# A hybrid attention, short-conv and expert layer: output weights split and out-projection begun inside the last attention pair, a shorter routing chain, and the first token tile in halves

**Trace summary.** How to read it: one execution, slowest core, us unless ns; L and a number is a source line. 1 busy time by engine, 2 the same in 40 slices (tenths; PEclk the granted TensorE clock), 3 DMA queues, 4 the chain that set the end, 5 groups by cost and what they waited for, 6 DMA issues and landing times. The chain is left out here.

```text
span 813.7 us, 13806 instructions
## 1 busy us (share of the span) xinstructions
PE 722.9 (89%) x4154; PEld 632.2 (78%) x4155; DVE 451.7 (56%) x663; ACT 311.9 (38%) x536; POOL 152.8 (19%) x188
## 2 busy tenths in 40 slices
PE   3899999799999999688999997789999999999940
PEld 2899996798898898676888866667778878777830
DVE  4521133844753925753532367658696676886415
ACT  5432221331433243332322213146675565665314
POOL 1130000020020020110000000113343333343323
PEclk9999999999999999758999997899999999999975
DMA  8612030100100100028453220358999779888238
GB/s 278 142 44 62 2 111 27 37 16 27 53 27 1 52 26 0 1 77 286 142 195 129 103 106 4 104 184 264 300 321 284 231 226 287 306 258 236 53 94 348
DMA packets 62090, 110.74 MB, mean 136 GB/s; under 512 B 21331, under 2 KB 37987, under 8 KB 62037
## 3 DMA queue, kind: packets, MB, share of 16 engines
q1 hardware_dynamic: 54420, 93.32, 33.5%
q0 software_dynamic: 7632, 16.93, 9.8%
HBM read 95.15 MB, written 27.00 MB: 150 GB/s over the span
## 5 line engine op out<-in xcount | busy, mean ns | idle before, releaser
L955 PE MATMUL banks<-b_xTh,b_wl 128*128 128x344 f32 x432 | 141.8, 328 | 5.3 <-DVE b_xTl L1315 4.9
L955 PE MATMUL banks<-b_xTh,b_wh 128*128 128x344 f32 x432 | 139.2, 322 | 0.0
L955 PE MATMUL banks<-b_xTl,b_wh 128*128 128x344 f32 x432 | 139.2, 322 | 0.0
L955 PE MATMUL banks<-b_eh,b_xgl 128*128 (+1 forms) x208 | 85.3, 410 | 6.5 <-DVE b_el L1593 5.0
L955 PEld LDWEIGHTS banks<-b_xTh,b_wl 128*128 128x128 f32 x432 | 82.3, 190 | 8.6 <-issue 8.0
L955 PE MATMUL banks<-b_eh,b_xgh 128*128 (+1 forms) x208 | 82.9, 399 | 0.0
L955 PE MATMUL banks<-b_el,b_xgh 128*128 (+1 forms) x208 | 82.9, 398 | 0.0
L955 PEld LDWEIGHTS banks<-b_xTl,b_wh 128*128 128x128 f32 x432 | 82.3, 191 | 0.0
L955 PEld LDWEIGHTS banks<-b_xTh,b_wh 128*128 128x128 f32 x432 | 82.2, 190 | 0.0
L635 POOL DMA_INDIRECT sum_rows<-b_mixedT,b_sum_i x25 | 47.1, 1884 | 137.5 <-DVE b_mixedT L1788 118.5
L709 ACT COPY b_hcb<-banks 128x344 f32<-128x344 f32 x36 | 16.0, 445 | 141.7 <-PE banks L955 141.7
(11 more groups left out here) (297 smaller groups left out, 1385.7 us busy)
## 6 DMA issues: line engine op xcount, KB each, us to landing
b_w_raw<-in_w_gate_dram SPq DMA_DIRECT2D x32, 512.0 KB, 6.9
b_w_raw<-in_w_up_dram SPq DMA_DIRECT2D x16, 512.0 KB, 7.9
b_junk<-in_w_up_dram SPq DMA_DIRECT2D x16, 512.0 KB, 5.8
b_gf<-in_w_down_dram SPq DMA_DIRECT2D x16, 512.0 KB, 5.7
b_mixedT<-in_w_down_dram SPq DMA_DIRECT2D x16, 512.0 KB, 7.1
b_w_raw<-in_w_in_dram SPq DMA_DIRECT2D x14, 512.0 KB, 3.7
b_w_raw<-in_w_out_dram SPq DMA_DIRECT2D x8, 512.0 KB, 3.3
b_x<-in_x_prompt_dram SPq DMA_DIRECT2D x8, 512.0 KB, 3.4
```

Of the source, the lines that this page charges most:

```text
L955: mm = pe.matmul(out, lhs[:, c, 0:n], rhs(c), start=c == 0 and x == 0, stop=c == chunks - 1 and x == 2)
```

**Old kernel.**

| what | value |
|---|---|
| median of 3 runs | 814.73 us (812.33 to 825.16) |
| the profiled execution, its time | 815.45 us |
| its span, first to last instruction | 813.7 us |
| mean granted TensorE clock | 0.948 |
| PE busy | 722.9 us (89%) |
| DVE busy | 451.7 us (56%) |
| ACT busy | 311.9 us (38%) |
| POOL busy | 152.8 us (19%) |
| HBM read, written | 95.15 MB, 27.00 MB |

**Task.**

```python
def sink_attention(q, k, v, valid, sinks):
    scores = jnp.einsum('...qkgd,...ckd->...kgqc', q, k).astype(jnp.float32) * (HEAD_DIM ** -0.5)
    scores = jnp.where(valid, scores, NEG_INF)
    sink = sinks.astype(jnp.float32).reshape(N_KV_HEADS, GQA_GROUP, 1, 1)
    m = jnp.maximum(scores.max(axis=-1, keepdims=True), sink)
    e = jnp.exp(scores - m)
    p = e / (e.sum(axis=-1, keepdims=True) + jnp.exp(sink - m))
    return jnp.einsum('...kgqc,...ckd->...qkgd', p.astype(v.dtype), v)
...
def hierarchical_moe(xt, w_group, b_group, w_fine, b_fine, w_gate, w_up, w_down):
    coarse = (xt @ w_group + b_group).astype(jnp.float32)
    g_sel = jnp.argmax(coarse, axis=-1)
    ...
    top_p, top_i = lax.top_k(jax.nn.softmax(fine_sel, axis=-1), TOP_K_FINE)
    ...
    hg = jnp.einsum('nd,edf->nef', xt, w_gate)
    hu = jnp.einsum('nd,edf->nef', xt, w_up)
    act = jax.nn.silu(hg) * hu * gates[:, :, None]
    return jnp.einsum('nef,efd->nd', act, w_down)
...
    xn = rmsnorm(x, norm1_g)
    proj = xn @ w_in
    ...
    z, new_u = causal_short_conv(gate_c * h, u_hist, conv_w)
    conv_out = gate_b * z
    mixed = jnp.concatenate([group_rmsnorm(attn, attn_out_g, N_HEADS),
                             group_rmsnorm(conv_out, conv_out_g, CONV_GROUPS)], axis=-1)
    x = x + mixed @ w_out
    xn2 = rmsnorm(x, norm2_g).reshape(n * t, D_MODEL)
    x = x + hierarchical_moe(xn2, ...).reshape(n, t, D_MODEL)
```

**Patch.** In the last attention pair, the eight chunks of the output weights get eight places (three weight buffers, four places in a region that is free after the input projection, and one buffer again); the loads of chunks 3 to 6 wait for the end of the input projection. ACT casts seven of them before it computes the last tile's exponentials. POOL subtracts four of the low parts, DVE the other four. TensorE turns the conv scales between the transposes and the weighted sum of the last tile. It runs the out-projection of tile 0 before it turns the last attention tile. The transposes of the last conv inputs move ahead into another bank, and there are other counts of idle products, whose results are not used.

In the routing, the one-tile calls of `first_of_max` fuse two operations, the prefix sum runs in a buffer with zeros in front of it (no copies, and no subtraction for the first tile), the ranks of tiles 6, 7 and 8 are computed in one call, and two splits of expert weights move behind the tables' inputs. The first gathered tile is transposed, cast, subtracted and multiplied in two halves. Eleven idle products stand behind the tables.

```diff
         PRIOR = CHUNKS + KC
+        LAST_OUT = KC - 1
+
+        def w_out_buf(c):
+
+            return w_out_in[:, c - WB, :] if WB <= c < LAST_OUT else w_raw[c % WB][:, :]
+
+        def w_raw_loads(b):
+
+            return arrived_in(CHUNKS + b) + 16 * (b == LAST_OUT % WB)
 
         def piece_buf(q):
...
 
-            for c in range(KC):
+            def load_w_out(c, arrived):
+                sp.dma_start(w_out_buf(c), w_out[0, c * P:(c + 1) * P, :]).then_inc(arrived, 16)
+
+            for c in range(WB):
                 sp.wait_ge(w_lo_ready, CHUNKS + c - WB + 1)
-                sp.dma_start(w_raw[c % WB][:, :], w_out[0, c * P:(c + 1) * P, :]).then_inc(w_arrived[c % WB], 16)
+                load_w_out(c, w_arrived[c])
+            sp.wait_ge(run_done, NB * CHUNKS)
+            for c in range(WB, LAST_OUT):
+                load_w_out(c, w_out_arrived[c - WB])
+            sp.wait_ge(w_out_lo_ready, LAST_OUT % WB + 1)
+            load_w_out(LAST_OUT, w_arrived[LAST_OUT % WB])
             sp.wait_ge(u_rows_ready, 1)
             sp.dma_start(new_conv_prompt[0, 0], u_rows[0:2, :]).then_inc(rows_stored, 16)
...
             sp.wait_ge(conv_ready, 2 * CC)
-            sp.wait_ge(atT_ready, TILES)
+            sp.wait_ge(pv_done, TILES)
             def load_x_again(t, k):
...
             pool.tensor_tensor(s_r[:, :], s_ms[:, :], exponent[0:NH, 0:NS], ALU.pow).then_inc(s_r_ready, 1)
-            with pool.Fori(0, CC) as i:
+            with pool.Fori(0, CC - 1) as i:
                 at_power(i * 2)
                 conv_power(i)
                 at_power(i * 2 + 1)
+
+            def w_out_lo(lo, hi):
+
+                for c in range(lo, hi):
+                    pool.wait_ge(w_hi_ready, CHUNKS + c + 1)
+                    pool.tensor_tensor(w_ol[:, c, :], w_out_buf(c), w_oh[:, c, :].bitcast(F32), ALU.subtract).then_inc(w_out_lo_ready, 1)
+
+            w_out_lo(0, AC // 2)
+            at_power(TILES - 2)
+            w_out_lo(AC // 2, AC)
+            conv_power(CC - 1)
+            at_power(TILES - 1)
             with pool.Fori(0, TILES) as t:
                 rsqrt(1, t, ms2_ready, eps2_added, rstd2_ready, P)
             rsqrt(1, TILES, ms2_ready, eps2_added, rstd2_ready, NS)
...
                 for c in range(lo, hi):
-                    act.wait_ge(w_arrived[c % WB], arrived_in(CHUNKS + c))
-                    act.copy(w_oh[:, c, :], w_raw[c % WB][:, :]).then_inc(w_hi_ready, 1)
+                    if WB <= c < LAST_OUT:
+                        act.wait_ge(w_out_arrived[c - WB], 16)
+                    else:
+                        act.wait_ge(w_arrived[c % WB], arrived_in(CHUNKS + c) if c < WB else w_raw_loads(c % WB))
+                    act.copy(w_oh[:, c, :], w_out_buf(c)).then_inc(w_hi_ready, 1)
 
             with act.Fori(0, CC - 2) as i:
                 pair(i)
             pair(CC - 2)
             probs_out(TILES - 2, 0)
+            w_out_hi(0, LAST_OUT)
             exps(TILES - 1, 1)
-            w_out_hi(0, 3)
+            w_out_hi(LAST_OUT, KC)
             probs_out(TILES - 1, 1)
-            w_out_hi(3, 6)
 
             def stage(t, k):
...
 
             act.wait_ge(conv_ready, 2 * CC)
-            act.wait_ge(atT_ready, TILES)
             stage(0, 0)
-            w_out_hi(6, KC)
+            act.wait_ge(pv_done, TILES)
...
                 for c in part or range(chunks):
-                    if first_chunk is not None:
-                        pe.wait_ge(w_lo_ready, first_chunk + c + 1)
+                    if first_chunk is not None and c < AC:
+                        pe.wait_ge(w_out_lo_ready, c + 1)
+                    elif first_chunk is not None:
+                        pe.wait_ge(w_lo_ready, first_chunk + 2 * (c - AC + 1))
                     for x, (lhs, rhs) in enumerate(passes):
                         mm = pe.matmul(out, lhs[:, c, 0:n], rhs(c), start=c == 0 and x == 0, stop=c == chunks - 1 and x == 2)
                 return mm
...
                     pe.wait_ge(atT_ready, t)
+                if between:
+                    between()
                 pe.wait_ge(pT_ready, t * 4 + 4)
                 for h in range(NH):
                     g = h // 2 % 2
...
 
-            def conv_scales(i, t1):
+            def turn_u():
+
+                pe.wait_ge(run_out, NB * CHUNKS)
+                pe.wait_ge(at_ms_ready, TILES - 1)
+                for c in range(CC):
+                    mm = pe.transpose(bank[0:2 + NS, 7, c * P:(c + 1) * P], u_last[:, c, :], ident[:, :])
+                mm.then_inc(u_turned, 1)
+
+            def conv_scales(i, t1, last=False):
                 pe.wait_ge(crs_row_ready, i + 1)
                 pe.wait_ge(scores_read, t1 * 2 + 2)
                 for t in range(ALLT):
-                    out = bank[:, t // 4, (t % 4) * P:(t % 4 + 1) * P] if t < TILES else bank[:, 2, P:2 * P]
+                    out = bank[:, t // 4, (t % 4) * P:(t % 4 + 1) * P] if t < TILES else bank[:, 5 if last else 2, P:2 * P]
                     mm = pe.transpose(out, crs_row[:, t * P:(t + 1) * P], ident[:, :])
                 mm.then_inc(crs_turned, 1)
 
@@ -1100,17 +1152,14 @@
                 weigh(t0, 0)
                 scores(t0 + 1)
                 if last:
-                    pe.wait_ge(run_out, NB * CHUNKS)
-                    idle_products(9, 7)
+                    turn_u()
+                    idle_products(20, 6)
                     turn_attention(t0)
+                    idle_products(4, 6)
                     pe.wait_ge(scores_read, t0 * 2 + 4)
                     conv_means(i)
                     pe.wait_ge(cms_ready, i + 1)
-                    weigh(t0 + 1, 1)
-                    pe.wait_ge(pT_ready, t0 * 4 + 8)
-                    conv_scales(i, t0 + 1)
-                    idle_products(6, 7)
-                    turn_attention(t0 + 1)
+                    weigh(t0 + 1, 1, lambda: conv_scales(i, t0 + 1, True))
                     return
                 project(m, 0)
                 pe.wait_ge(scores_read, t0 * 2 + 4)
...
                 mm.then_inc(places_done, 1)
 
-            pe.wait_ge(u_rows_ready, 1)
...
 
-            idle_products(5, 7)
             project_out(0, 0)
+            turn_attention(TILES - 1)
+            pe.wait_ge(atT_ready, TILES)
+            pe.wait_ge(u_rows_ready, 1)
+            pe.wait_ge(w_r_ready, 1)
...
             table(gates_in_ready, bank[:, 7, 0:2 * PLANNED], 0, 2).then_inc(gates_done, 1)
+            idle_products(11, 3)
 
 
...
                     mm = pe.transpose(bank[:, c // 4, (c % 4) * P:(c % 4 + 1) * P], xg[k][:, c * P:(c + 1) * P], ident[:, :])
+                    if c == KC // 2 - 1 and not late(u):
+                        mm.then_inc(half_turned, 1)
                 mm.then_inc(xg_turned, 1)
 
             def gate_and_up(u, k, j, at):
-                pe.wait_ge(xgT_ready, u + 1)
+                if late(u):
+                    pe.wait_ge(xgT_ready, u + 1)
+                else:
+                    pe.wait_ge(half_ready, 1)
                 if late(u, 2):
                     pe.wait_ge(hid_ready, u - 1)
                 pe.wait_ge(w_lo_ready, j * PIECES + (PRIOR + GU))
                 gu = [lambda c, w=w: w[:, ds(at, EW)].rearrange("p (v c f) -> p v c f", v=3, c=KC)[:, 0:2, c, :] for w in (eh, el)]
-                product(bank[:, 2 + k, :].rearrange("p (v f) -> p v f", v=2), (xgh, xgl), gu[0], gu[1], P).then_inc(h_done, 1)
+                out = bank[:, 2 + k, :].rearrange("p (v f) -> p v f", v=2)
+                if not late(u):
+                    product(out, (xgh, xgl), gu[0], gu[1], P, part=range(KC // 2))
+                    pe.wait_ge(xgT_ready, 1)
+                product(out, (xgh, xgl), gu[0], gu[1], P, part=range(0 if late(u) else KC // 2, KC)).then_inc(h_done, 1)
...
             turn_tokens(0, 0, 16)
-            idle_products(5, 3)
             gate_and_up(0, 0, 0, 0)
...
                 gated(i)
+                w_out_lo(AC, AC + 1)
                 conv_means_out(i)
                 attention_out(t0)
-                w_out_lo(0, 3)
+                w_out_lo(AC + 1, AC + 2)
                 spread_rstd(i)
+                dve.wait_ge(u_turned, 1)
+                dve.wait_ge(kvs_stored, 32)
+                dve.tensor_copy(u_rows[:, :], bank[0:2 + NS, 7, :]).then_inc(u_rows_ready, 1)
+                conv_out(i, 5)
+                w_out_lo(AC + 2, KC)
+                mix_lo(0, 0)
                 norm_heads(t0 + 1, 1)
-                conv_out(i)
+                mix_lo(1, 1)
                 scale_heads(t0 + 1)
                 attention_out(t0 + 1)
 
...
                     dve.wait_ge(w_hi_ready, CHUNKS + c + 1)
-                    dve.tensor_tensor(w_ol[:, c, :], w_raw[c % WB][:, :], w_oh[:, c, :].bitcast(F32), ALU.subtract).then_inc(w_lo_ready, 1)
+                    dve.tensor_tensor(w_ol[:, c, :], w_out_buf(c), w_oh[:, c, :].bitcast(F32), ALU.subtract).then_inc(w_lo_ready, 2)
 
             stage(0)
...
             last_pair(CC - 1)
```

(97 more changed lines are left out.)

10 lines of the change are left out of this document (1 added, 9 removed).

**Effect.** The kernel now needs 0.89% less time.

The changed kernel takes 809.8 us (median of 20 runs, 804.37 to 817.23), the kernel before 816.91 us (median of 20 runs, 811.29 to 825.16). The ratio is 0.9911, with a 95% interval of 0.9884 to 0.9938: about 7 us faster, where 20 us were forecast.

The account below looks back on a forecast made before the run. Where the change acts, the prediction took a chain, not the matrix products, to bound the kernel. It summed 15 us (out-projection) and 5 us (routing and first gathered tile) to 20 us, forecasting 795.5 us, range 788 to 805.

Parts of the forecast that it names:

- the out-projection half: Last attention pair: first output tile ends near 367 against 382.4, so 15 us won, bounds 10 to 18.
- the step that let POOL subtract four low parts: Output weights before the out-projection: split earlier, four chunks on POOL; part of the 15 us, no price to VectorE named.
- its danger: POOL's long subtractions hold back its two powers, making conv scales and first output tile late, clock low; about 822 us.
- the wait before the fall of the clock: Before the last weighted sum: extra idle products fill it; about 2 us won from a higher clock.
- The shorter chain of ranks, scan and maxima: Routing: two rank chains become one, with shorter maxima and scan; about 2.5 us go.
- The halves with the warmer clock: First gathered tile, turned tokens to first expert product: about 2.5 of 4.4 us go.
- the 5 us: Routing and first gathered tile together: the 5 in the sum 15 + 5 = 20 us.
- one chain: Before the expert stage: the 20 us lie nearly all on the only path to it; its TensorE work is unchanged.

Follow-up runs that it names:

- the fifth: Changed kernel with all low parts of the output weights on VectorE and without the eleven idle products behind the tables; 800.32 us, ratio to the kernel before 0.9789.

**Why the prediction was wrong.**

**The main cause.** The change puts four subtractions of 128x1024 (low parts of the output weights) on POOL, which is GpSimd, while VectorE works on the chain that leads to the last attention tile's exponentials. Operations on VectorE that had nothing to do with them waited for POOL: a step of eight columns took 2.20 us and not 0.23 us, another 1.77 us and not 0.17 us, two multiply-adds 4.59 us and not 2.60 us. These delays add up to 5.56 us, and the exponentials began 5.55 us later. With all low parts on VectorE the kernel takes 799.51 us (ratio 0.981 to the kernel before, against 0.9911 for the change); with the same four subtractions put back on POOL as mere load, their results read by nobody, it takes 808.22 us (0.989). That pair differs in nothing else. It is 8.7 us apart by the medians (about 6.5 us by the ratios), with no overlap of the runs, and 9.2 us apart by the sum of the second output tile (56.66 against 65.90 us after the turn of attention tile 5).

**The Trainium skill on it.** The page "SBUF — State Buffer", section "Who interferes with whom", says that VectorE and GpSimd share one pair of ports under an exclusive lock: a VectorE operation with two SBUF inputs contends with a GpSimd operation that reads SBUF, one in a two-port mode contends with GpSimd, a reduction never, and whichever of the two was issued later is blocked until the other is done. By that rule, the trace agrees: the operations held were multiply-adds on two SBUF tiles (4.59 us against 2.60), a small step on two SBUF tiles (1.77 against 0.17) and a tensor_scalar from SBUF (2.20 against 0.23), and the reduction of 128x2048 beside a subtraction took 2.29 us with it and without it. Which mode the tensor_scalar ran in no run here shows.

**The step that failed.** The forecast took 15 us for the out-projection half, with bounds of 10 to 18, by when the first output tile is done; it measured 7.4 us at that tile's sum (53.18 us after the turn of attention tile 5, and not 60.53) and 6.6 us at the second tile's. The rest of the term holds: with all low parts on VectorE it measures 16.4 and 15.6 us. What failed is the step that let POOL subtract four low parts at no price to VectorE. The prediction named POOL as its danger, but in the wrong way: it feared that POOL's subtractions would be long and hold back the powers that POOL computes behind them. They were long, 6.28 us for the two beside the conv taps and 2.36 and 2.35 us for the two beside VectorE's mask and reduction, where VectorE takes 1.22 us for one; but both powers began within 0.3 us of their input. The harm went the other way, to VectorE.

**The clock.** The prediction expected the added idle products to fill the wait before the fall of the clock, and the weighted sum of the last attention tile to gain about 2 us from it. In the changed kernel's trace it took 6.93 us at a granted clock of 0.50, against 7.06 before. The idle products stand behind a turn that waits for VectorE, and the block made TensorE stand still for 5.20 us in front of them. Without the block it stood still for 1.24 us, the half level came earlier and was shorter (0.83 as the mean over 20 us, against 0.76 with POOL's load), and the weighted sum took 3.75 us. In this pair these 3.2 us are the larger part of what the block cost beyond its own 5.5 us. They are not a fixed part of it. Two more kernels have the block: in the one without the eleven idle products behind the tables the weighted sum took 3.68 us, and with the out-projection half alone it took 4.38 us. The sum of the second output tile came 65.94 and 63.13 us after the turn of attention tile 5 in them. Over all the traces that is 63.1 to 65.9 us with the block (four kernels) and 55.9 to 56.7 us without it (three kernels): 5.5 us of the 6.5 to 10 us between them are the blocking itself, and what comes on top varies with where the half level falls, which no run here controls.

**The routing.** The shorter chain of ranks, scan and maxima was forecast at 2.5 us and measured 1.66 us in the changed kernel, 2.1 us in three others (1.5 us in the fifth). The halves with the warmer clock were forecast at 2.5 us and measured 2.33 us from the turned tokens to the first product. Both mechanisms were right. But the eleven idle products behind the tables hold TensorE: at a mean granted clock of 0.66 they last 4.02 us, and the tokens are turned when they are through, 9.09 us after the gather's issue, where before the change they were turned after 6.09 us, behind a wait for the transfer. So the 5 us became 1.0 us by the marks (last logits to first product 27.36 us after, 28.35 before). The prediction read these products as a gain alone and did not put their end against the landing of the gather.

**What the idle products are worth.** Taking them out makes the tokens turn 4.90 us after the gather, and then the first expert products run at half clock; the kernel takes 809.29 us instead of 809.8, no difference. The change's out-projection half alone takes 807.61 us, a ratio of 0.9897 (0.984 to 0.9953), which is the whole change's 0.9911 within its interval. On the kernel with all low parts on VectorE, the new routing with and without the idle products measures 0.981 and 0.9789 (799.51 and 800.32 us), the old routing 0.9783 (803.41 us); the intervals are over 1% wide and overlap. So the routing half's own worth, 0 by the ratios and 3 to 4 us by the medians, is not settled by the times; the traces show only that it reaches the second gathered tile 0 to 1 us sooner when the idle products run at half clock, about 2 us sooner without them, and about 4 us sooner in the one trace where they ran at the full level.

**What was right.** The direction, that nearly everything before the expert stage is one chain (the gain at the first expert product, 7.71 us, is the gain at the end), and the size of the out-projection half without the block (16.4 us at the first output tile's sum, with all low parts on VectorE). The idle products behind the tables did raise the clock for the first expert products (0.50 us for the first of them, 0.79 us without them); in the times nothing of this gain is left.

**What to carry to other kernels.**

Before work is moved from VectorE to GpSimd, look at what VectorE does at that time, not only at whether GpSimd is free: a moved operation can cost more on the critical chain than it would have taken in VectorE's own waits (here 6.5 to 9 us for four subtractions of 1.2 us). Idle products that keep TensorE's clock up are ordinary work in its queue; at half clock they last nearly twice as long (4.96 us against 2.70 us here), so count their end, at the low level, against the arrival of what comes behind them. And when runs scatter by 1 to 2%, compare traces by marks counted from an event just ahead of the change, since two profiled executions can differ by more ahead of it than the change is worth (9.01 us here).

**What the runs showed of the hardware that was not expected.**

- An operation of eight columns on VectorE can last as long as a whole GpSimd subtraction of 1024 columns: 2.20 us instead of 0.23 us, ending within 0.03 us of POOL's. It works the other way too: the two subtractions that shared their time with the conv taps took 6.28 us on POOL together, the two that lay beside the mask and the reduction 2.36 and 2.35 us.
- The kernel's runs scatter with the granted clock in stretches that the change doesn't touch: 0.85 against 1.00 in the 40 us from 200 to 240 us, with TensorE busy for 38.99 us in both, is two stretches of about 7 us at 0.50 (the first begins just ahead of the window), and with a few more like them one trace is 9.01 us behind by 330 us. TensorE's pauses of about 1 us ahead of these stretches stand in both traces. Why the clock fell in one execution and not in the other stays open.
- The eleven idle products took 4.96 us at a mean granted clock of 0.52, 4.02 us at 0.66 and 2.70 us at 1.00. The table's products ahead of them took 4.05 us at 0.50 and 2.20 us at 1.00. Together this moved the first expert product from 8.01 to 12.10 us after the gather's issue between two kernels with the same routing code.
